# Issuing the samples' old keys before the cache pages have landed: a wait on SyncE's queue replaced

### What is the reference?

```python
z = rmsnorm(x) @ w_in                      # q, k, v, forget gate, two gates
A = fox_sample(q, k, v, lf, cache_k[page_table], cache_v[page_table], cache_lf[page_table])  # 8 pages x 128 tokens
B = dsw_sample(qd, kd, vd, state_k, state_v)     # dilated window over 1024 old keys and values
m = sigmoid(ga) * (A @ w_o_fox) + sigmoid(gb) * (B @ w_o_dsw)
x = x + m @ w_out
x = x + (silu(u @ w_gate) * (u @ w_up)) @ w_down      # u = rmsnorm(x), hidden width 2816
```

### What does the change do?

Before, SyncE's queue waited until all eight page gathers had landed. Now it waits for the last value product instead, which is also what GpSimd waits for ahead of issuing the gathers. Everything else, the order of SyncE's issues included, is as it was.

```diff
             for n in range(RING, U_WO + 2):
                 unit(n)
-            for n in range(NPG):
-                sp.wait_ge(cache_in[n], 16)
+            wait_block_used(sp, VDW)
             sp.dma_start(dkT, dk).then_inc(dsw_in, 16)
             for c in range(NDW):
                 sp.dma_start(dvr[c], dv[c]).then_inc(dsw_in, 16)
```

### Where does the old version spend its time?

The page is one execution under the profiler, slowest core; times in us unless marked ns, Lnnn a source line. Parts: engine busy times, 40 slices in busy tenths (PEclk is TensorE's granted clock), DMA queues, the critical chain, the costliest instruction groups (busy, mean ns, idle before and its releaser), DMA issues.

```text
span 355.9 us, 9843 instructions; the slowest of 8 cores (351.8 to 355.9 us)
## 1 busy us (share of the span) xinstructions
PE 295.3 (83%) x4553; PEld 247.9 (70%) x4553; DVE 94.1 (26%) x207; ACT 113.7 (32%) x185; POOL 23.7 (7%) x45
## 2 busy tenths in 40 slices
PE   0689955999989998999979999777778658585897
PEld 0389954788589997787337647677778658585797
DVE  0893233310051457300131722011012111221200
ACT  3666675440321669411022614600140000000000
POOL 2135000010000000100351000000000000000000
PEclk9999996999999999899968999969898896989999
DMA  7999999791094019900399599999999999997600
GB/s 166 314 326 336 369 155 163 152 339 52 13 300 163 2 61 325 315 12 0 26 220 290 183 284 339 332 343 341 339 344 341 328 313 325 326 342 254 201 21 18
DMA packets 14793, 80.73 MB, mean 227 GB/s; under 512 B 2964, under 2 KB 3284, under 8 KB 8160
## 3 DMA queue, kind: packets, MB, share of 16 engines
q1 hardware_dynamic: 11568, 74.73, 67.1%
q0 software_dynamic: 1184, 4.23, 4.3%
q10 hardware_dynamic: 2000, 1.15, 2.1%
HBM read 79.26 MB, written 5.02 MB: 237 GB/s over the span
## 4 chain that ended last, share of the span: by engine, by line
PE 72%; issue 13%; DVE 8%; ACT 4%; DMA 3%; SPq 0%; ACTq 0%
PE psum L790 30%; PE psum L919 16%; PE psum L858 11%; PE psum L838 3%; DMA x_whole<-x 3%; DVE w_rest L600 3%; PE psum L809 3%; DVE x_rest L610 2%; PE psum L931 2%; PE psum L811 1%; ACT w_rounded L439 1%; PE psum L963 1%; PE psum L981 1%; DVE x_squared L607 1%; PE psum L1000 1%
## 5 line engine op out<-in xcount | busy, mean ns | idle before, releaser
L790 PE MATMUL psum<-normed,unit_place 128*64 128x68 f32 x1408 | 53.1, 244 | 21.0 <-issue 20.9
L790 PEld LDWEIGHTS psum<-normed,unit_place 128*64 128x64 f32 x1408 | 51.3, 157 | 22.7 <-issue 22.3
L790 PE MATMUL psum<-x_own_normed,unit_place 128*64 128x68 f32 x768 | 28.1, 236 | 10.6 <-issue 10.2
L790 PEld LDWEIGHTS psum<-x_own_normed,unit_place 128*64 128x64 f32 x768 | 26.2, 148 | 6.3 <-issue 5.4
L600 DVE TENSOR_TENSOR w_rest<-unit_place,w_rounded 128x2048 fp32r<-128x2048 f32 x8 | 18.3, 2287 | 31.0 <-ACT w_rounded L439 30.9
L584 ACT ACTIVATE ffn_sigmoid<-ffn_gate_and_up 128x68 f32<-128x68 f32 x22 | 5.6, 259 | 62.9 <-DVE ffn_gate_and_up L771 62.9
L790 PE MATMUL psum<-hidden,unit_place 128*64 128x68 f32 x704 | 21.3, 223 | 1.7 <-issue 1.7
L790 PEld LDWEIGHTS psum<-hidden,unit_place 128*64 128x64 f32 x704 | 21.1, 137 | 1.9 <-issue 1.9
L771 DVE TENSOR_TENSOR ffn_gate_and_up<-psum,rstd 128x136 f32<-128x136 f32 x22 | 6.5, 299 | 59.4 <-PE psum L790 53.8
L919 PE MATMUL psum<-w_rounded,x_rounded 128*128 128x512 f32 (+1 forms) x80 | 21.9, 418 | 0.0
L919 PE MATMUL psum<-w_rest,x_rounded 128*128 128x512 f32 (+1 forms) x80 | 20.2, 395 | 0.0
(11 more groups left out here) (205 smaller groups left out, 368.9 us busy)
## 6 DMA issues: line engine op xcount, KB each, us to landing
unit_place<-ff SPq DMA_DIRECT2D x22, 1024.0 KB, 22.0
unit_place<-win SPq DMA_DIRECT2D x20, 1024.0 KB, 17.3
unit_place<-dn SPq DMA_DIRECT2D x16, 704.0 KB, 10.6
unit_place<-wo SPq DMA_DIRECT2D x4, 1024.0 KB, 12.1
unit_place<-wx SPq DMA_DIRECT2D x4, 1024.0 KB, 15.2
x_whole<-x SPq DMA_DIRECT2D x4, 516.0 KB, 11.5
win_k<-sk SPq DMA_DIRECT2D x1, 2040.0 KB, 38.3
win_v<-sv SPq DMA_DIRECT2D x1, 2040.0 KB, 50.9
```

Source lines behind the costliest of these rows:

```text
L790: i = mm(out[g:g + 64], w_[:, g:g + 64], x_, start=start, stop=stop)
```

### How fast was the old version?

| what | value |
|---|---|
| time, median of 3 runs | 364.05 us (361.42 to 365.15) |
| span of the profiled execution, slowest core | 355.9 us (cores: 351.8 to 355.9) |
| TensorE matmul busy | 295.3 us, 83% of the span |
| chain that ended last, by engine | PE 72%, issue 13%, DVE 8%, ACT 4%, DMA 3% |
| DMA | 80.73 MB, mean 227 GB/s |
| landing of one `ff` unit, median | 22.0 us after its issue |

### Did it help?

Change in run time: +3.2%.

| | before | after |
|---|---|---|
| time, median of 4 runs each | 363.16 us (361.42 to 365.15) | 375.07 us (370.74 to 375.81) |
| ratio, 95% interval | | 1.0315 (1.0229 to 1.04) |
| span of the profiled execution, slowest core | 355.9 us | 374.0 us |
| span, median of the 8 cores | 355.5 us | 366.3 us |
| first gather to ready page sums, median of the cores | 23.7 us (21.6 to 25.5) | 41.7 us (40.5 to 43.3) |

The kernel became slower by 11.9 us.

The account below looks back on a forecast made before the run. TensorE's prompt attention and the page gathers run side by side; early loads delay the pages, so TensorE stops likely 5 us, less 3 us returned later: +2 us, 366 us, 8 times in 10 between 360 and 372 us.

Parts of the forecast that it names:

- The slack of 7 us: At TensorE's first read of the page sums: pages added up by 197.1 us, read at 204.4 us, about 7 us spare.
- The delay of the pages: Page gathers sharing DMA engines with early loads: pages end near 209 us instead of 197, between 203 and 215 us.
- the far end of the range: Page gathers' end: 215 us if two `wx` units also get in beside them.
- The price of the bytes: DMA traffic beside the gathers: 4.6 MB at 336 GB/s are 14 us, less 2 us, added to the pages' end.
- The 3 us given back: Behind the page sums: smaller load backlog, perhaps a shorter 3.29 us stop, and more feed-forward units landed, put at 3 us.
- the forecast's reasons: Load backlog at 228 us shrinks by 4 us, the 3.29 us stop may shrink, feed-forward meets more landed units.
- The strongest other way: Pages land before 204 us, early loads shorten the 3.3 us stop and later ones: about 359.5 us; over 1% faster 0.22.

### Why the forecast had the mechanism and missed the size

**What was forecast.** That the loads brought forward would share the DMA engines with the gathers of the cache pages, that the pages would come some 12 us later (6 to 18 us were thought possible), that TensorE, with 7 us of slack, would stand about 5 us in front of them, that 3 us would come back later, and that the sum is +2 us, 366 us in a range of 360 to 372 us. Measured: 375.07 us against 363.16 us, +11.9 us.

**The main cause.** The page gathers come about 18 us later, with SyncE's loads beside them on the same DMA engines (252 packets of the gathers in 6 us on the slowest core, where it was 487 before), and TensorE, which works in program order (on the slowest core it ran nothing from 204.7 to 219.6 us), stands a median of 15.6 us (10.2 to 19.5) in front of the page sums. Over the cores the way from the first gather to the ready sums grew from a median of 23.7 us to 41.7 us. It follows how much traffic of SyncE's queue runs beside it. It was 29.5 us with the 2.5 MB of old keys and values alone, 34.8 us with two `wo` units more, and 39.9 us and 41.7 us, on two chips, with two `wx` units on top. The time goes with it: on the cores with an undisturbed clock (a mean granted clock of 0.905 or more) the median span was 0.1 us below, 3.7 us above and 8.6 us above that of the kernel before on the same chip. In the first comparison the median span of the cores grew by 10.8 us.

**Two terms of the sum were mis-sized, the slack and the delay of the pages.** The forecast had 12 us of delay less 7 us of slack, a stop of 5 us. Measured were 18 us of delay and, over the cores, a median slack of some 3 us, which makes 15 us; the stop measured was 15.6 us.

**The slack of 7 us** was read on one core, core 3, the one with the most. In that same execution of the kernel before, the sums were ready 4.8 to 6.0 us ahead of their reader on three other cores and less than 1 us ahead on the last four. On two of these, cores 4 and 6, TensorE already stood 3.2 and 2.0 us for them. Its wait on core 4 of the kernel before (us in total, times, longest):
```profile
PE psum L969 <- POOL logf_pages L423: 3.2, 1, 3.2
```
The forecast also had the old keys and values in time before the change. On core 3 they were; on three other cores TensorE stood for the old values, 0.6, 3.5 and, on core 7, 4.9 us:
```profile
PE psum L1000 <- DMA dsw_sample_values<-dv: 4.9, 1, 4.9
```

**The delay of the pages**, 12 us for a measured 18 us, went wrong by one step: the two `wx` units were taken as the far end of the range. They wait for a gate block that is done in the middle of the gathers. On the slowest core after the change they were issued at 191.0 us, 15 us behind the first gather. In the kernel before, the products of that block ended at 190.9 us on core 3, 16 us behind its first gather:
```profile
186.77 4.09 PE L790 MATMUL psum<-x_own_normed,unit_place 128*64 128x68 f32 x84 [0.67 <-issue]
```
Holding these units back took 5 to 7 us off the pages' way.

The price of the bytes did not fail, though that is in part luck. The forecast set 336 GB/s, read where weight units ran alone, and took 2 us off without a source. With the `wx` units in, 6.7 MB, its own sum gives 20 - 2 = 18 us, as measured. Without them it gives 12 us, and with these units held back the delay was 11 us (34.8 less 23.7 us). But while the three queues ran together the engines moved only 245 GB/s (184 to 194 us) and 280 GB/s (194 to 204 us). And beside weight packets of some 7 KB the gathers moved less than a third of the bytes, 0.55 MB of 1.7 MB from 202 to 208 us. They ended near the end of all that was queued beside them: the last page landed at 219.0 us, the two `wx` units, issued from 191.0 us on, 23.9 and 28.1 us after their issue, and from 219 to 224 us the DMA share was 0.00. So nearly the whole of the traffic counted as delay. With the same weights cut into packets of 2 KB, and issued more slowly for it, the delay was 11 us and the span of the undisturbed cores 2.3 us above the kernel before in place of 8.6 us (on another chip); which of the two did it was not separated.

**The 3 us given back** were not too many: at the first reader of the page sums the cores were 16.3 us behind (199.5 to 215.8 us, medians), at the end of the sample's attention 15.9 us, at the end of the span 10.8 us. So 5 us came back in the merge and the feed-forward layer. Which of the forecast's reasons did that was not isolated.

**Not in the sum at all** was TensorE's clock: it fell to 0.50 within the stop, and on the slowest core stayed there to beyond 229 us. With TensorE kept busy through the stop the granted clock in the 20 us behind it was 0.91 to 1.00 in place of 0.58 to 0.90, and the time was 381.6 us beside 380.7 us: it is a companion of the loss, not its cause.

**The strongest other way**, the pages in time and 359.5 us, failed with the pages: no core kept them ahead of their reader. Its idea that the early loads shorten what follows was borne out in part, by those 5 us; they could not pay for a stop of 15 us. That it is the late feed-forward loads behind the stop that cost is not borne out. From the end of the sample's attention to the end of the span the cores took a median of 126.8 us after the change and 132.7 us before, so the way behind the stop became shorter, and the whole of the loss already stands at the first reader of the page sums. With the page sums' products moved behind the prompt's attention these loads went out some 5 to 8 us earlier, and the span of the undisturbed cores was still 11.7 us above the kernel before.

### What carries over to other kernels?

A wait in a queue can be there for another queue's sake. Before it is dropped, count the packets and the bytes that will run beside the transfer that is needed first: here the gathers moved 150 packets in 6 us beside 153 packets of loads, with 0.55 of 1.7 MB, and their last page landed at 219.0 us, near the end of those loads. Where only part of the loads is wanted early, put the wait behind that part; here the old keys and values alone could go ahead at no cost. Slack read on one core is not the program's: look at the same row on all cores before it enters a sum.

### What did the runs show of the hardware that was not expected?

- In the stretches of the changed kernel shown above, three queues on the same DMA engines moved nearly equal numbers of packets, not of bytes (252, 254 and 253; later 150, 153 and 149), although their packets held from some 0.3 to 7.3 KB on average. With the weights cut into smaller transfers the counts were equal on four cores (core 1: 287, 288 and 289) and unequal on the other four (core 2: 209, 327 and 240).
- The stores of the new keys and values landed late: `k_new`, 272 KB, 38.9 us behind its issue on the slowest core after the change, and `v_own`, 256 KB, 41.8 us, where in the kernel before it was 9.7 to 10.7 us on the two cores for which the profile gives it (5 and 7). The wait on `v_own` became SyncE's next one, 26.4 us on the slowest core. The 1280 packets of these stores were through by 190 us in the kernel before (core 3) and by 219 us after the change.
